# A hybrid decoder step in one launch: scores ahead of the transposes, a free bank for the second item, stores moved to another queue, dummy activations ahead of table changes

## Chip, cores and metric

The kernel runs on the 8 NeuronCores of one Trainium2 chip, as one launch of the same program with other data on each core. The metric is the device time of the slowest core, in microseconds. Before the change it is 624.1 us, the median of two runs. All arithmetic is fp32.

## The reference, cut

Two layers work on 512 prompt tokens and on 8 sequences of 4 sampled tokens. Layer 0 is a state-space layer with a GLU, then a ConvFFN, then a gated per-layer embedding. K and V are made once behind it. Layer 1 is sliding-window attention over them, then again a ConvFFN and an embedding.

```python
def _window_attention(xn, k_blk, v_blk, bias, mask, w_q, q_norm, sinks, w_o):
    q = _rmsnorm((xn @ w_q).reshape(...), q_norm)              # 16 heads of 64, 4 K/V heads
    s = jnp.einsum('nbtkrd,nbskd->nbkrts', q, k_blk) * HEAD_DIM ** -0.5
    s = s + bias                                               # T5 relative bias
    s = jnp.where(mask, s, -jnp.inf)
    m = jnp.maximum(jnp.max(s, axis=-1, keepdims=True), sink)
    pr = jnp.exp(s - m)
    w = pr / (jnp.sum(pr, axis=-1, keepdims=True) + jnp.exp(sink - m))
    o = jnp.einsum('nbkrts,nbskd->nbtkrd', w, v_blk)
    return o.reshape(n, l, N_HEADS * HEAD_DIM) @ w_o

def _conv_ffn(xn, buf, w_up, conv_w, conv_b, w_down):
    ext = jnp.concatenate([buf, xn @ w_up], axis=1)
    c = conv_b + sum(ext[:, k:k + l] * conv_w[k] for k in range(3))
    gate, val = jnp.split(c, 2, axis=-1)
    return (silu(gate) * val) @ w_down, ext[:, l:]
```

## The kernel before

**Tiling.** Each core owns 64 prompt tokens (and what lies ahead of them: 200 columns in layer 0, 70 in layer 1, four of them sampled tokens) and one sampled sequence. Activations stand as features by tokens, 128 rows to a chunk, 8 chunks (`HX`, normed `XN`, which is `Z`). All synchronization is written by hand with semaphores; each engine runs one list of instructions in order.

**Weights.** `UNITS` is the order of 94 weight units of 1 MB: glu, ffn(0), ple(0), wk, wv, four wq, four wo, ffn(1), ple(1). They go through `W`, a ring of 16 slots. SP loads unit u (L293) into the slot of unit u - 16 once PE has signalled its last use of that one. Units 62 to 67 so follow wk, wv and wq; unit 68 is the first that waits for wo(0).

**Norms.** For a norm, ACT squares four pairs of chunks (`squares(s, b, l)`, L1025, b from 0 to 3); PE sums each pair with a matmul of ones (`norm_sums`, L686); ACT takes the root (`root`, L1029, function Sqrt); DVE inverts (L1439) and scales the chunks into `XN`; then PE goes on. Sqrt, Sigmoid, Silu, Exp and Gelu need different tables on ACT; Square, Copy and Identity run with any. The table load (ACT_TABLE_LOAD) is put in automatically ahead of the first activation that needs it. Squares 2 and 3 wait for the sums of the pair two before, since `SQ` has two buffers, and for DVE's update of `HX`.

**Heads.** Behind the norm for K and V, PE makes K (bank 0), V (bank 1) and Q in two halves (banks 2 and 3). `head(h)` norms them per head: ACT squares (L1101) and takes the root (L1105), DVE inverts (L1500) and scales into `KN` (h = 0) or `QN` (h = 1, 2), and raises `head_done`.

**Attention.** There are 9 items: eight groups of two heads of the core's 66 prompt rows, and as number 4 (`MID`) one item for the sampled tokens of all heads. Item n goes through:

- PE `scores(n)`: into banks 2*(n%2) and one more (L832; the sampled item L826), signal `att_scored`. From n = 2 on it waits for `att_max` of item n - 2, which frees the banks. The sampled item waits for `QS`, copied by POOL (L495) behind `head_done` 3.
- DVE `maxima(n)`: adds the bias into `PB` with the row maximum (L1516), then the negated maximum with the sink (L1175, L1522), signal `att_neg`.
- ACT `exps(n)`: Exp with row sums (L1128, L1130), signal `att_exp`.
- DVE `sums_of(n)`: the sum, its reciprocal and `DREC`, a diagonal matrix of it (L1528 to L1531), signal `att_probs`.
- PE `turn_probs(n)`: transposes and scales at once, `PB` by `DREC`, into bank 4 + n%2 (L850; sampled L844), signal `att_turned`.
- ACT `take_turned(n)`: copies to `PTS`, signal `att_pt`. It stands behind `exps(n + 1)`.
- PE `values(n)`: `PTS` with V (L868) into banks 6 and 7, signal `att_out`.

PE's loop is turn_probs(n), scores(n + 2), values(n - 1). DVE's order is head(0), head(1), maxima(0), head(2), then maxima(n + 1), sums_of(n). `warm(n, bank)` issues n matmuls of 408 columns whose result nobody reads (L530); each shows as two records in the profile. Behind attention ACT copies the result to `OT`, and PE multiplies with wo (L669, out of `OT`).

**Stores.** The five outputs of K and V (`vt_out` twice, `vw_out`, `kn_out`, `kw_out`) are issued by ACT (L917) behind head(2) and ahead of item 0's exps.

Of the kernel before, what the change touches and what calls it, by code (L numbers as in the profile page):

```python
# [120 lines left out]
def build(nc, wall, xs, uz, hx, lam, bmat, gq, cmat, h0, consts, vec, cpar, mask, kmask, past, pt, kct, vcache, ktrows,  # L121
          vrows, snk, snks, rb, rbs, oh, bias_rows, y_out, fs_out, vs_out, tails_out, kn_out, vt_out, kw_out, vw_out):
    with ExitStack() as ctx:
# [27 lines left out]
        ONES = perm("ONES", [P, P])  # L151
        EPSB = perm("EPSB", [P, 1])
        VEC = perm("VEC", [P, V_N])
        CP = perm("CP", [P, 2, 4, 2 * FC])
# [124 lines left out]
        def group_of(n):  # L279

            return None if n == MID else n - (n > MID)

        def maxed(n):

            return 2 * (n + 1) - (n >= MID)
# [5 lines left out]
        def _(sp):  # L291
# [46 lines left out]
            for t0 in range(0, NP1, COPIES):  # L338
                n = min(COPIES, NP1 - t0)
                load(BIAS[t0:t0 + n, :, 0:KEYS], window(t0, n, 0, KEYS), "bias_in")  # L340
            for u in range(RING, len(UNITS)):
                unit(u)
        BIAS_DMAS = -(-NP1 // COPIES)

# [158 lines left out]
        def _(pe):  # L503
# [312 lines left out]
            def scores(n):  # L816
                g, bank = group_of(n), 2 * (n % 2)
                if n >= 2:

                    pe.wait_ge(sem("att_max"), maxed(n - 2))  # L820
                if g is None:
                    pe.wait_ge(sem("qs_ready"), 1)
                    for at0, cols in ((0, WIN), (WIN, NT1)):
                        for kh in range(KVH):
                            keys = KCT[:, kh // 2, :] if at0 == 0 else KN[:, kh // 2, NT0 - NT1:NT0]
                            last = mm(BK[32 * kh:32 * kh + 32, bank, at0:at0 + cols], QS[:, kh, :], keys, start=True, stop=True,  # L826
                                      skip_group_check=True)
                else:

                    pe.wait_ge(sem("head_done"), 3 if n else 2)  # L830
                    for a in range(2):
                        last = mm(BK[0:NP1, bank + a, 0:KEYS], QN[rows_of(a), g, 0:NP1], KN[rows_of(a), g // 4, 2:NP0], start=True, stop=True,  # L832
                                  skip_group_check=True)
                last.then_inc(sem("att_scored"), 1)
# [38 lines left out]
            pe.wait_ge(sem("att_in"), 80)  # L873
            pe.wait_ge(sem("v_done"), 1)
            scores(0)
            scores(1)
            warm(4, 7)
            for n in range(ITEMS):
                turn_probs(n)
                if n + 2 < ITEMS:  # L880
                    scores(n + 2)
                if n:
                    values(n - 1)
# [25 lines left out]
        def _(act):  # L909
# [6 lines left out]
            def store(dst, src):  # L916
                act.dma_start(dst, src).then_inc(sem("out_done"), 16)  # L917
                outs[0] += 16

            act.wait_ge(sem("ones_set"), 1)  # L920
# [111 lines left out]
            for i in range(4):  # L1032
                act.wait_ge(sem("glu_made"), 2 * i + 1)
                if i >= 2:
                    act.wait_ge(sem("h_done"), i - 1)
                for v in range(2):
                    col = V_BGLU + KC + 2 * i + v
                    last = A(SG[:, i % 2, v, :], BK[:, 2 * i % 4, NT0 * v:NT0 * v + NT0], ACT.Sigmoid, bias=VEC[:, col:col + 1])
                last.then_inc(sem("sig_made"), 1)
                if i:  # L1040
                    squares(0, i - 1, 0)
            squares(0, 3, 0)
            root(0, 7, 0)
# [32 lines left out]
            def ple(l):  # L1076
                s, nt = (1, 4)[l], NTL[l]
                for b in range(4):
                    squares(s, b, l)
# [3 lines left out]
                for i in range(4):  # L1083
# [4 lines left out]
                    if i and l == 0:  # L1088
                        squares(s + 1, i - 1, l)
                if l == 0:  # L1090
                    squares(s + 1, 3, l)

# [19 lines left out]
            head(2)  # L1112
            act.wait_ge(sem("v_done"), 1)
            store(vt_out[0:P, :], VTOK[:, 0, :])
            store(vt_out[P:P + NT1, :], VTOK[0:NT1, 1, :])
            store(vw_out[WIN - STEPS:WIN, :], VTOK[NP1:NT1, 1, :])
            store(kn_out, KN[:])
            store(kw_out[:, :, WIN - STEPS:WIN], KN[:, :, NP0:NT0])

# [26 lines left out]
            for n in range(ITEMS + 1):  # L1146
# [4 lines left out]
                if n == MID + 3:  # L1151
                    take_out(0)
            take_out(1)
            for b in range(4):
                squares(3, b, 1)
# [6 lines left out]
            act.wait_ge(sem("rows_out"), 16)  # L1162
            act.wait_ge(sem("out_done"), outs[0])


        @block.vector
        def _(dve):
# [335 lines left out]
            def maxima(n):  # L1503

                g, m, bank = group_of(n), SM[:, n % 3], 2 * (n % 2)
                dve.wait_ge(sem("att_scored"), n + 1)
# [6 lines left out]
                else:  # L1513
                    for a in range(2):
                        head_n = 8 * (g // 4) + 4 * a + g % 4
                        nc.vector.tensor_tensor_reduce(out=PB[0:NP1, n % 3, a, 0:KEYS], in0=BK[0:NP1, bank + a, 0:KEYS],  # L1516
                                                       in1=BIAS[:, head_n, :], scale=1.0, scalar=NEG, op0=A_, op1=ALU.max,
# [20 lines left out]
            maxima(0)  # L1538
            head(2)
            for n in range(ITEMS):  # L1540
                if n + 1 < ITEMS:
                    maxima(n + 1)
                sums_of(n)
            for b in range(4):
                if b < 2:
# [182 lines left out]
```

## Time and profile before

| | |
|---|---|
| Median of two runs | 624.1 us (621.15 and 627.05) |
| The profiled execution | 627.61 us |
| Its span, slowest core (core 4) | 625.8 us |
| Spans of the 8 cores | 611.0 to 625.8 us |
| Mean granted TensorE clock, core 4 | 0.891 |
| PE busy | 529.4 us (85% of the span) |
| DVE, ACT, POOL busy | 250.3, 169.6, 109.2 us |
| DMA | 109.90 MB, mean 176 GB/s |

A span runs from a core's first to its last instruction. The profiled execution's own time is 1.8 us longer than the span. PE, PEld, DVE, ACT, POOL and SP are the engines (PEld is PE's weight load, which overlaps its matmuls; SPq and ACTq stand for DMA issues of these engines). The granted clock is a share of 2.4 GHz. Waits are put down to the instruction that released them; "issue" is time in which an engine waited for nothing that the profile shows. Modelled ends of matmuls overlap the next one's start a little.

### The profile page before, as it was taken

Reading aid. Unit: us, or ns where it says so; the run is one execution under the profiler, and the core shown is the slowest. Engines: PE = TensorE matmul, PEld = TensorE weight load, DVE = VectorE, ACT = ScalarE, POOL = GpSimd, SP = SyncE. Lnnn points to the kernel's source line nnn. Section 1 sums busy time; section 2 is a strip of 40 time slices with the busy share of each in tenths; the row PEclk is TensorE's granted clock in tenths of the full one; section 3 lists DMA queues with packets and bytes.
Section 4 is the critical chain, followed back from the end, with each engine's and each line's share of the span. In section 5 each row is a group of like instructions: output and inputs, shape, how many; then the busy total and the mean of one; then the engine's idle time right before and its main releaser. Section 6 shows DMA issues by size and latency. Waiting matters only on the chain. (4 is left out here: it accounts for less than half of the span.)

```text
span 625.8 us, 14357 instructions; the slowest of 8 cores (611.0 to 625.8 us)
## 1 busy us (share of the span) xinstructions
PE 529.4 (85%) x6254; PEld 480.5 (77%) x6254; DVE 250.3 (40%) x661; ACT 169.6 (27%) x471; POOL 109.2 (17%) x221
## 2 busy tenths in 40 slices
PE   0385667999999999999999989999767896687896
PEld 0144456778998999999999989988446786677895
DVE  6969999553113321222222252432633041222231
ACT  2434222272102422211222222121333052222340
POOL 1799996000000000000000040000000000000000
PEclk9996857699999999999999997999775798887887
DMA  8922000002999999755555553443900479999101
GB/s 177 336 80 42 2 2 1 3 2 87 313 341 294 336 336 338 286 201 202 203 185 192 188 189 121 159 184 132 299 1 2 163 246 327 338 333 298 56 9 20
DMA packets 20507, 109.90 MB, mean 176 GB/s; under 512 B 4700, under 2 KB 7465, under 8 KB 8154
## 3 DMA queue, kind: packets, MB, share of 16 engines
q1 hardware_dynamic: 17552, 107.38, 51.0%
q10 hardware_dynamic: 2892, 1.60, 1.3%
q8 instruction: 49, 0.80, 0.5%
q14 instruction: 14, 0.11, 0.1%
HBM read 107.63 MB, written 1.60 MB: 175 GB/s over the span
## 5 line engine op out<-in xcount | busy, mean ns | idle before, releaser
L669 PE MATMUL BK<-Z,W 128*64 128x70 f32 (+1 forms) x2752 | 249.8, 279 | 13.0 <-issue 12.8
L669 PEld LDWEIGHTS BK<-Z,W 128*64 128x64 f32 (+1 forms) x2752 | 245.4, 168 | 16.2 <-issue 16.0
L1175 DVE SCALAR_TENSOR_TENSOR CB<-EB,CP,CB 128x202 f32<-128x202 f32 (+1 forms) x176 | 61.6, 392 | 193.6 <-ACT CB L1071 192.2
L669 PE MATMUL BK<-AB,W 128*64 128x70 f32 (+1 forms) x1056 | 93.8, 281 | 10.4 <-issue 6.1
L669 PEld LDWEIGHTS BK<-AB,W 128*64 128x64 f32 (+1 forms) x1056 | 90.5, 173 | 11.3 <-issue 11.3
L914 ACT ACTIVATE EB<-BK 128x392 f32<-128x392 f32 (+1 forms) x88 | 20.1, 281 | 196.5 <-PE BK L669 196.5
L476 POOL TENSOR_SCALAR TAILS<-EB 128x8 f32<-128x8 f32 x44 | 9.0, 205 | 339.5 <-ACT EB L914 339.5
L1071 ACT ACTIVATE CB<-EB,CP 128x202 f32<-128x202 f32 (+1 forms) x88 | 39.3, 494 | 1.5
L513 PE MATMUL BK<-UZ 128*128 128x512 f32 x24 | 12.9, 704 | 25.8 <-DMA UZ<-uz 25.8
L530 PE MATMUL BK<-CON,ONES 128*128 128x408 f32 x72 | 34.1, 597 | 0.0
L513 PEld LDWEIGHTS BK<-UZ 128*128 128x128 f32 x24 | 5.4, 231 | 32.5 <-issue 32.5
L601 PEld LDWEIGHTS BK<-U,KBD 128*128 128x128 f32 x128 | 21.8, 236 | 1.6 <-issue 1.4
L601 PE MATMUL BK<-U,KBD 128*128 128x182 f32 (+7 forms) x128 | 22.5, 340 | 0.0
L545 PE MATMUL BK<-CON,PC 128*128 128x128 f32 x64 | 12.8, 351 | 10.1 <-ACT PC L914 9.0
L985 ACT ACTIVATE KBD<-BK,CON 128x128 f32<-128x128 f32 x64 | 17.2, 402 | 12.6 <-PE BK L565 12.6
L1025 ACT ACTIVATE SQ<-HX 128x400 f32<-128x400 f32 (+1 forms) x20 | 8.7, 448 | 42.2 <-DVE HX L1475 17.5
L1175 DVE SCALAR_TENSOR_TENSOR TMP<-BK,VEC,SG 128x200 f32<-128x200 f32 x8 | 3.0, 422 | 41.9 <-PE BK L669 41.9
L530 PEld LDWEIGHTS BK<-CON,ONES 128*128 128x128 f32 x72 | 13.7, 214 | 7.5 <-issue 6.6
L545 PEld LDWEIGHTS BK<-CON,PC 128*128 128x128 f32 x64 | 9.4, 182 | 12.8 <-issue 11.4
L619 PEld LDWEIGHTS BK<-CA,HSV 64*32 64x32 f32 x256 | 4.3, 124 | 18.7 <-DVE HSV L1397 15.7
L619 PE MATMUL BK<-CA,HSV 64*32 64x128 f32 x256 | 7.0, 328 | 12.6 <-DVE HSV L1397 12.6
L406 POOL TENSOR_TENSOR TAB<-CA,PR 128x256 f32<-128x256 f32 (+2 forms) x16 | 17.6, 1119 | 0.5
(230 smaller groups left out, 589.1 us busy)
## 6 DMA issues: line engine op xcount, KB each, us to landing
W<-wall SPq DMA_DIRECT2D x94, 1024.0 KB, 7.7
XS<-xs SPq DMA_DIRECT2D x2, 1040.0 KB
UZ<-uz SPq DMA_DIRECT2D x1, 2080.0 KB, 21.3
HX<-hx SPq DMA_DIRECT2D x1, 832.0 KB, 24.7
BIAS<-bias_rows SPq DMA_DIRECT2D x4, 194.0 KB
BC<-bmat SPq DMA_DIRECT2D x1, 512.0 KB, 15.2
CC<-cmat SPq DMA_DIRECT2D x1, 512.0 KB, 22.7
PT<-pt SPq DMA_DIRECT2D x1, 400.0 KB, 11.2
```

The source lines that it names most:

```text
L406: last = G.tensor_tensor(tab[k], src[o ^ k], PR[:, row + k, pairs].unsqueeze(2).to_broadcast([P, nq, n]), ALU.mult)
L476: G.tensor_scalar(TAILS[:, l, FC * u + 2 * j:FC * u + 2 * j + 2], src, 1.0, 1.0, ALU.mult, ALU.mult).then_inc(sem("tails_set"), 1)
L513: mm(BK[:, 3, :], tokens[:, P * n:P * n + P], tokens[:, 256 * n:256 * n + 512], start=True, stop=True)
L530: mm(BK[:, bank, 0:C_PERM], ONES[:], CON[:, 0:C_PERM], start=True, stop=True)
L545: last = tr(BK[:, turn_bank(n), at0:at0 + P], PC[:, 2 * n + q, r].rearrange("p j c -> p (j c)"), IDN)
L601: last = mm(ybank(f)[:, :, t:CH], KBD[:, f % 2, t].rearrange("p b c -> p (b c)"), u[:, :, 0:CH - t], start=t == 0, stop=False, skip_group_ ...
L619: last = mm(BK[32 * q:32 * q + 32, 2 + a, 0:P], HSV[rows, f % 2, r, q, :], CA[rows, r, FQ * f + q, 1:CH + 1, :].rearrange("p t c -> p (t c)"),
L669: last = mm(BK[c:c + n, bank, at0:at0 + nt], w[:, c:c + n], x, start=start, stop=stop, skip_group_check=True)
L914: return A(out, in_, ACT.Copy, **kw)
L985: last = A(KBD[:, f % 2, :, b, :], src, ACT.Copy, scale=CON[:, C_KM + b:C_KM + b + 1])
L1071: A(CB[:, s_, u, v, 0:np_ + 6], EB[:, s_, u, v, 2:np_ + 8], ACT.Identity, bias=CP[:, l, 0, ch:ch + 1], scale=CP[:, l, 3, ch:ch + 1]).then_ ...
L1175: return nc.vector.scalar_tensor_tensor(out=out, in0=in0, scalar=scalar, in1=in1, op0=op0, op1=op1)
```

## The change

1. PE's attention loop becomes scores(n + 2), turn_probs(n), values(n - 1).
2. Item 1 writes its second half to bank 7 and not to bank 3 (`score_bank`), and it and item 2 wait for `head_done` 2 only. Items from 3 on wait for 3. DVE does head(2) behind maxima(1) and sums_of(0).
3. The warming matmuls are spread: three ahead of scores(0), one ahead of scores(1), three behind it, all on bank 4, in place of four behind scores(1) on bank 7.
4. The five stores move from ACT to SP, between the loads of unit 67 and unit 68. ACT's last wait counts them.
5. `primed(f)` is an activation of one element per partition into `JUNK`, with function f, so that the table load comes there. It is called with Sqrt ahead of the fourth squares of the norm behind glu, ahead of the first squares in both ple, ahead of the fourth squares of the norm for K and V, and ahead of the first squares behind attention; with Exp behind head(2).

```diff
+        def score_bank(n, a):
+            return 7 if n == 1 and a else 2 * (n % 2) + a
@@ SP
-            for u in range(RING, len(UNITS)):
+            for u in range(RING, AT[("wo", 0)] + RING):
                 unit(u)
+            sp.wait_ge(sem("v_done"), 1)
+            sp.wait_ge(sem("head_done"), 1)
+            for dst, src in ((vt_out[0:P, :], VTOK[:, 0, :]), (vt_out[P:P + NT1, :], VTOK[0:NT1, 1, :]),
+                             (vw_out[WIN - STEPS:WIN, :], VTOK[NP1:NT1, 1, :]), (kn_out, KN[:]),
+                             (kw_out[:, :, WIN - STEPS:WIN], KN[:, :, NP0:NT0])):
+                sp.dma_start(dst, src).then_inc(sem("out_done"), 16)
+            for u in range(AT[("wo", 0)] + RING, len(UNITS)):
+                unit(u)
@@ PE
-                    pe.wait_ge(sem("head_done"), 3 if n else 2)
+                    pe.wait_ge(sem("head_done"), 3 if n >= 3 else 2)
@@ PE
+            warm(3, 4)
             scores(0)
+            warm(1, 4)
             scores(1)
-            warm(4, 7)
+            warm(3, 4)
             for n in range(ITEMS):
-                turn_probs(n)
                 if n + 2 < ITEMS:
                     scores(n + 2)
+                turn_probs(n)
                 if n:
                     values(n - 1)
@@ ACT
+            def primed(f):
+                A(JUNK[:], EPSB[:], f)
@@ ACT, behind the GLU
+            primed(ACT.Sqrt)
             squares(0, 3, 0)
             root(0, 7, 0)
@@ ACT, ple
             def ple(l):
+                primed(ACT.Sqrt)
                 for b in range(4):
                     squares(s, b, l)
...
                 if l == 0:
+                    primed(ACT.Sqrt)
                     squares(s + 1, 3, l)
@@ ACT, heads
             head(2)
-            act.wait_ge(sem("v_done"), 1)
-            store(vt_out[0:P, :], VTOK[:, 0, :])
...
-            store(kw_out[:, :, WIN - STEPS:WIN], KN[:, :, NP0:NT0])
+            primed(ACT.Exp)
@@ ACT, behind attention
             take_out(1)
+            primed(ACT.Sqrt)
             for b in range(4):
                 squares(3, b, 1)
@@ DVE
             maxima(0)
-            head(2)
             for n in range(ITEMS):
                 if n + 1 < ITEMS:
                     maxima(n + 1)
                 sums_of(n)
+                if n == 0:
+                    head(2)
```

## Rows read from the trace of the kernel before

**Rows 1.** The page's head: span, instructions, spans of the cores
```profile
span 625.8 us, 14357 instructions; the slowest of 8 cores (611.0 to 625.8 us)
```

**Rows 2.** Windows of core 4: from:to, length, busy time of engines, PE clock, DMA
```profile
454.60:460.80 6.20, 3.05 (x33) 2.15 (x32) 2.97 (x18) 2.67 (x12) 0.00 (x0) 0.99 0.00 0
460.80:486.00 25.20, 19.92 (x156) 15.46 (x156) 7.75 (x46) 8.80 (x42) 0.00 (x0) 0.50 0.01 2
516.50:582.00 65.50, 46.66 (x1197) 45.08 (x1194) 14.52 (x62) 14.91 (x54) 4.34 (x24) 0.80 0.95 321
582.00:601.00 19.00, 19.00 (x536) 19.00 (x534) 6.56 (x28) 7.46 (x27) 1.85 (x10) 0.81 0.02 5
```

**Rows 3.** Timeline of PE, attention's start: start us, us, what, [idle before <-releaser]
```profile
444.68 0.55 PE L832 MATMUL BK<-KN,QN 64*66 64x194 f32 x4
448.86 0.92 PE L832 MATMUL BK<-KN,QN 64*66 64x194 f32 x4 [3.63 <-DVE QN L1175]
449.71 5.07 PE L530 MATMUL BK<-CON,ONES 128*128 128x408 f32 x8
...
457.62 0.90 PE L850 MATMUL BK<-DREC,PB 66*128 66x66 f32 x8 [1.72 <-DVE DREC L1531]
...
458.92 0.45 PE L868 MATMUL BK<-PTS,VTOK 128*64 128x66 f32 x8
460.81 1.54 PE L850 MATMUL BK<-DREC,PB 66*128 66x66 f32 x8 [1.43 <-DVE DREC L1531]
```

**Rows 4.** Timeline of DVE, same stretch: maxima(0), head(2), end of sums_of(0)
```profile
445.42 0.35 DVE L1516 CUSTOM_DVE_ANT_0 PB<-BK,BIAS 66x194 f32<-66x194 f32 x1 [1.02 <-PE BK L832]
...
446.29 0.16 DVE L1522 TENSOR_TENSOR SM<-SM,SNK 66x2 f32<-66x2 f32 x1
446.37 1.89 DVE L1500 RECIPROCAL HR<-HR 128x280 f32<-128x280 f32 x1
...
451.21 0.29 DVE L1531 TENSOR_TENSOR DREC<-CON,SM 66x132 f32<-66x132 f32 x1
```

**Rows 5.** Timeline of ACT, same stretch: the first stores, the Exp table
```profile
444.79 2.04 ACTq L917 DMA_DIRECT2D vt_out<-VTOK  x2
...
448.42 1.28 ACT L1128 ACT_TABLE_LOAD   x1 [3.14 <-issue]
```

**Rows 6.** Timeline of PE, attention's end and the first wo matmuls
```profile
481.18 1.54 PE L850 MATMUL BK<-DREC,PB 66*128 66x66 f32 x8 [1.17 <-DVE DREC L1531]
482.65 0.71 PE L868 MATMUL BK<-PTS,VTOK 128*64 128x66 f32 x8
483.29 1.57 PE L850 MATMUL BK<-DREC,PB 66*128 66x66 f32 x8
...
487.69 9.18 PE L669 MATMUL BK<-OT,W 128*64 128x70 f32 x235
```

**Rows 7.** Waits: who <- for whom: us in total, times, longest us
```profile
ACT SQ L1025 <- DVE HX L1475: 17.5, 2, 14.3
...
ACT SQ L1025 <- DVE HX L1551: 12.6, 1, 12.6
```

**Rows 8.** Timeline: the norms ahead of ffn(0) and ahead of K and V
```profile
194.15 0.96 ACT L1025 ACTIVATE SQ<-HX 128x400 f32<-128x400 f32 x2 [5.68 <-PE BK L686]
194.74 1.62 PE L686 MATMUL BK<-SQ,ONES 128*128 128x200 f32 x8 [0.28 <-ACT SQ L1025]
195.13 1.28 ACT L1029 ACT_TABLE_LOAD   x1
196.42 0.43 ACT L1029 ACTIVATE RSTD<-BK,EPSB 128x200 f32<-128x200 f32 x1
...
416.78 0.54 ACT L1025 ACTIVATE SQ<-HX 128x400 f32<-128x400 f32 x1 [0.47 <-DVE HX L1484]
...
418.63 0.43 ACT L1029 ACTIVATE RSTD<-BK,EPSB 128x200 f32<-128x200 f32 x1
```

**Rows 9.** Waits of PE from 500 to 620
```profile
PE BK L669 <- issue: 18.8, 10, 2.3
```

More of the change, by code:

```diff
@@ L152, in build @@
         EPSB = perm("EPSB", [P, 1])
+        JUNK = perm("JUNK", [P, 1])
         VEC = perm("VEC", [P, V_N])
@@ L340, in _ @@
                 load(BIAS[t0:t0 + n, :, 0:KEYS], window(t0, n, 0, KEYS), "bias_in")
-            for u in range(RING, len(UNITS)):
+            for u in range(RING, AT[("wo", 0)] + RING):
                 unit(u)
+            sp.wait_ge(sem("v_done"), 1)
[6 more added lines that the diff above has]
+                unit(u)
+        SP_STORES = 5
         BIAS_DMAS = -(-NP1 // COPIES)
@@ L816, in scores @@
             def scores(n):
-                g, bank = group_of(n), 2 * (n % 2)
+                g, bank = group_of(n), score_bank(n, 0)
                 if n >= 2:
@@ L828, in scores @@
                 else:
-                    pe.wait_ge(sem("head_done"), 3 if n else 2)
+                    pe.wait_ge(sem("head_done"), 3 if n >= 3 else 2)
                     for a in range(2):
-                        last = mm(BK[0:NP1, bank + a, 0:KEYS], QN[rows_of(a), g, 0:NP1], KN[rows_of(a), g // 4, 2:NP0], start=True, stop=True,
+                        last = mm(BK[0:NP1, score_bank(n, a), 0:KEYS], QN[rows_of(a), g, 0:NP1], KN[rows_of(a), g // 4, 2:NP0], start=True, stop=True,
                                   skip_group_check=True)
@@ L1112, in _ @@
             head(2)
-            act.wait_ge(sem("v_done"), 1)
-            store(vt_out[0:P, :], VTOK[:, 0, :])
-            store(vt_out[P:P + NT1, :], VTOK[0:NT1, 1, :])
-            store(vw_out[WIN - STEPS:WIN, :], VTOK[NP1:NT1, 1, :])
-            store(kn_out, KN[:])
-            store(kw_out[:, :, WIN - STEPS:WIN], KN[:, :, NP0:NT0])
+            primed(ACT.Exp)
             def exps(n):
@@ L1162, in _ @@
             act.wait_ge(sem("rows_out"), 16)
-            act.wait_ge(sem("out_done"), outs[0])
+            act.wait_ge(sem("out_done"), outs[0] + 16 * SP_STORES)
         @block.vector
@@ L1503, in maxima @@
             def maxima(n):
-                g, m, bank = group_of(n), SM[:, n % 3], 2 * (n % 2)
+                g, m, bank = group_of(n), SM[:, n % 3], score_bank(n, 0)
                 dve.wait_ge(sem("att_scored"), n + 1)
@@ L1515, in maxima @@
                         head_n = 8 * (g // 4) + 4 * a + g % 4
-                        nc.vector.tensor_tensor_reduce(out=PB[0:NP1, n % 3, a, 0:KEYS], in0=BK[0:NP1, bank + a, 0:KEYS],
+                        nc.vector.tensor_tensor_reduce(out=PB[0:NP1, n % 3, a, 0:KEYS], in0=BK[0:NP1, score_bank(n, a), 0:KEYS],
                                                        in1=BIAS[:, head_n, :], scale=1.0, scalar=NEG, op0=A_, op1=ALU.max,
```

## The prediction

> **What bounds the kernel now.** I read the page's head first, then the windows, then the timeline of PE, DVE and ACT through the attention stage, then the waits. The slowest core spans 625.8 us and the fastest 611.0 [rows 1]. The profiled execution took 627.61 us, 1.8 us more than its span and 3.5 us more than 624.1, the median of two runs (621.15 and 627.05). I make the sum on that execution and take it off the median.
>
> PE is nearly always busy outside attention, so a stage that starts earlier ends earlier, unless a transfer holds it. Attention is the loose part. From 454.6 to 460.8 PE is busy 3.05 of 6.2 us at a granted clock of 0.99 (the 2.4 GHz level). From 460.8 to 486.0 it is busy 19.9 of 25.2 us at 0.50 (the 1.2 GHz level) [rows 2]. The reader is to see a ring of waits: turn_probs(n) is followed on PE by scores(n+2), DVE's maxima(n+2) wait for these scores, sums_of(n+1) stands behind the maxima on DVE, and turn_probs(n+1) waits for it. PE idles 1.72 and 1.43 us before two of the turns, waiting for DREC, at a distance of 3.19 us from turn to turn (457.62 to 460.81) [rows 3].
>
> The stage also starts badly. scores(1) waits 3.63 us for head(2), because its second half would land in bank 3, where Q still stands. Then four warming matmuls hold PE for 5 us from 449.71, although DREC(0) is ready at 451.50 [rows 3, 4]. ACT issues five stores and loads the Exp table only at 448.42, while maxima(0) were done at about 446.45 [rows 4, 5].
>
> **The start of attention after the change.** Six warming matmul records come ahead of scores(0). Eight took 5.07 us, mostly at the half level, so 0.63 each; at the full level, which PE held up to 447, I take half of it, 0.33, and 2.0 us for six (below: 0, if they fit into an idle stretch; above: 3.8 us at the half level). scores(0) moves from 444.68 to 446.7 [rows 3]. DVE starts 0.74 us behind scores and needs 1.03 us up to the negated maximum: 448.5 [rows 4]. scores(1) now goes to banks 2 and 7 and waits for no head; with one warming matmul ahead it is there at about 448.5, so DVE is free until 449.6 for maxima(1). The stores have left ACT. The Exp load (1.28 us) runs at 445.3 to 446.6, hidden by the wait for the maxima. From ACT's start on item 0 to the end of DREC(0) it took 449.70 to 451.50, 1.80 us [rows 4, 5], so DREC(0) is there at 450.3. Now head(2) follows on DVE, 2.4 us (446.37 to the 448.8 at which scores(1) was released) [rows 3, 4]: 452.75. Then maxima(2) and sums_of(1), 1.03 and 0.67 us: DREC(1) at 454.45, turn_probs(1) at 454.5. Before it started at 457.62: a lead of 3.1 us.
>
> What the moved wait holds: scores(3) waits for head_done 3, and behind it on PE stand turn_probs(1) and values(0). Neither could run before 454.4 anyway, so this wait costs nothing. POOL's four copies for the sampled item start on head_done 3 too; scores(4) wants them at about 456.6, two microseconds after they can be done.
>
> **The loop.** With scores(n+2) ahead of turn_probs(n), the maxima of the next item run while PE turns this one, and the ring is cut. What remains is the slowest engine. DVE needs 1.70 us an item. PE needs, at the half level, 1.47 us for a turn (481.18 to 482.65), 0.64 for values (482.65 to 483.29) [rows 6] and 0.85 for scores (448.86 to 449.71) [rows 3], 2.96 in all; at the full level turn and scores together are 1.30 us (457.62 to 458.92), so about 1.75 with values. Which level is the main choice. Between 450.2 and 456, PE has only scores(2), turn 0, scores(3), turn 1 and values(0) to do, about 3.6 us of small work in 5.8. In the kernel before it fell to half at 460.8 after just such a stretch, busy 3.05 of 6.2, and small matmuls did not raise it again up to 486.0 although busy for four fifths [rows 2]. So I take half from 454 on. From turn 1 to turn 8 PE runs seven turns, seven values and five scores: 10.3 + 4.5 + 4.25 = 19.0 us. turn_probs(8) starts at 454.5 + 19.0 = 473.5, before at 483.29 [rows 6]: **9.8 us gained**. The tail from that turn to the first wo matmul, 4.40 us (483.29 to 487.69), stays, with its warming. Bounds: 8 us, if scores(0) comes at the half level or the loop has gaps of 0.2 us an item; 11.5 us, if the clock falls two items later.
>
> The page TensorE: Matmul & The Clock Gate of the Trainium skill (Part 1) says that the clock falls after the engine has stood idle and comes back once it has been kept busy. By that rule the denser loop would not fall, which is the first rival; the fall at 460.8 with idle pieces of at most 1.72 us speaks against it [rows 2, 3].
>
> **The dummies for Sqrt.** Each is a table load of 1.28 us and an ACTIVATE of about 0.2. There are five. Two stand where ACT idles 14.3 and 3.2 us for the end of ffn, one where it idles 12.6 us for wo [rows 7]: hidden. What they save is small, since the next Sqrt waited for PE's sums anyway. Two stand between the third and the fourth squares, and these I price as losses. In the norm ahead of ffn(0) ACT does the two squares back to back (194.15 to 195.11), loads until 196.41 and takes the root at 196.42 [rows 8]. After: third square to 194.63, load and dummy to 196.1, fourth square to 196.6, PE's sums about 1.0 us, root at 197.6: **1.2 us lost**. In the norm ahead of K and V the third square ends at 416.31 (0.47 before the fourth) and the fourth starts at 416.78; with load and dummy it starts at 417.8 and the root comes at 419.4 instead of 418.63: **0.75 us lost** [rows 8]. The 1.0 us for the sums is bounded by 1.3 (fourth square's end at 417.32 to the root) and by the 0.8 that four matmul records of this form need (eight took 1.62). Below nothing: if ACT's wait were longer on other cores, both losses are zero. Together 1.9 us, between 0 and 3.
>
> The Trainium skill (ScalarE: Activation LUTs, What ACT_TABLE_LOAD costs) prices a switch at some 2.66 us with its drain; the rows show 1.29 from load to ACTIVATE (195.13 to 196.42) [rows 8]. By the page the two exposed loads would cost 2.8 us more, an estimate, and the time would be 619.1.
>
> **The stores.** On SP they stand behind the load of the last wq slot and ahead of unit 68, which waits for wo anyway. Their two semaphores are set before 444. Nothing is queued behind them that could start before 478. They cost nothing; without that cover it would be at most the 3.6 us that issuing them took on ACT (444.79 to 448.42) [rows 5].
>
> **Behind attention.** ffn(1) has PE idle 18.8 us in ten pieces [rows 9] while DMA is 0.95 busy, and DMA is done at 582 [rows 2]. The weights from unit 68 on are released by wo, so their stream starts earlier by the same amount, and the end keeps its distance: the gain reaches it.
>
> Sum: 9.8 less 1.9 is 7.9 us; the profiled execution would come to 619.7, the median to **616.2 us**, 1.3% less.
>
> **Rivals.**
> 1. PE keeps the full level through the loop (chance 0.10). For it: the loop would leave PE no idle piece of a microsecond. Against it: rows 2. The loop would run by PE and DVE at 1.75 us an item, turn 8 at 454.5 + 12.3 = 466.8, 16.5 us earlier, and the tail half as long, 2.2 more: 624.1 - 16.5 - 2.2 + 1.9 = 607.3.
> 2. On the other side: the gain does not get past ffn(1), because the weight stream and not PE sets its end, and the losses of the two norms remain: 626.0 (0.07). For it: DMA 0.95 busy and PE's 18.8 us of idle. Against it: DMA is idle (0.02) from 582 to 601 with PE busy throughout. It decides only if the last unit lands later than PE wants it, which needs a stream some 30 us later.
> 3. The ring is cut but the wait for the sampled item's copies takes its place: scores(4), now ahead of turn_probs(2), holds PE until POOL is done. It has 2 us of slack; a POOL late by 6 us would give 620 (0.05).
>
> **How the numbers follow.** Forecast 0.78, rivals 0.10, 0.07 and 0.05. The forecast's own range: gain 8 to 11.5, losses 0 to 3, and 1.5 us for the spread of runs, that is 612 to 621. To leave out no more than 2 in 10, 610 to 621. About 2% is what a measurement can tell from no change here (the runs before lie 0.9% apart). Faster by over 2% is below 611.6: the first rival and the forecast's lower edge, 0.16. Slower by over 2% needs 636.6, which no case gives: 0.03. Within 2%: 0.81.
>
> **What would show it.** Right: turn_probs(1) about 3 us earlier relative to head(1); turns 3 us apart in the loop at clock 0.50, with no PE idle for DREC; ACT's root of the two norms 1.2 and 0.75 us later against the end of the matmuls ahead; the Exp load hidden; distance from wo to the end unchanged within 2 us. Wrong: turns 1.8 us apart at 1.00 (rival 1), a longer tail (rival 2), PE waiting for QS (rival 3).

## The result: slower, because pairs of cores fall to a lower clock in ffn(0)

| | before | after |
|---|---|---|
| Median (lowest, highest, executions) | 627.23 us (621.15, 636.41, 10) | 644.41 us (636.9, 659.1, 11) |
| Ratio | | 1.026, 95% interval 1.0176 to 1.0344: slower, by 2% or more not settled |
| Spans of the 8 cores in the profile | 611.0 to 625.8 us | 604.5 to 650.4 us |

The forecast was 616.2 us in a range of 610 to 621. The time lies 28 us above it and outside the range. A ratio compares only executions in which neither half of the chip was clearly slower than the other, here three of the changed kernel, and a fallen pair (see below) can be in them too.

The page of the changed kernel, of core 2, which ended last (head; the granted clock in 40 slices; the chain of waits by engine):

```profile
span 650.4 us, 14376 instructions; the slowest of 8 cores (604.5 to 650.4 us)
...
PEclk9997868999998888888888899888887588878899
...
PE 32%; issue 3%; DVE 1%; ACT 0%; ACTq 0%
```

The chain names no new wait: it is PE, on its own matmuls. What is new stands in the clock row, where a long run of eights takes the middle of the span. The spans and clocks by core say whose it is:

```profile
core 0: 609.2 us, clock 0.928
core 1: 604.5 us, clock 0.925
core 2: 650.4 us, clock 0.852
core 3: 646.0 us, clock 0.854
core 4: 641.1 us, clock 0.855
core 5: 637.7 us, clock 0.864
core 6: 605.2 us, clock 0.935
core 7: 606.8 us, clock 0.929
```

Four cores end at 604.5 to 609.2 us, faster than any core before [rows 1]. The other four end some 30 to 45 us later, and they are two pairs of neighbours. The windows of core 0 and core 2 (from:to, length, PE busy, PE clock, DMA share, GB/s) show the place:

```profile
core 0: us, PE busy (x), PEclk, DMA share, GB/s
206.00:368.00 162.00, 162.00 (x960) 1.00 0.69 245
...
core 2: us, PE busy (x), PEclk, DMA share, GB/s
206.00:368.00 162.00, 162.00 (x792) 0.81 0.60 210
```

Both cores are busy for all of the 162 us, but core 2 gets through 792 matmul records in it and core 0 through 960. The ratio is 0.825, and the granted clock is 0.81 against 1.00. The end of ffn(0) in the timeline of PE, on core 0 and then on core 2:

```profile
377.65 7.33 PE L684 MATMUL BK<-AB,W 128*128 128x200 f32 x32 [4.09 <-DVE AB L1487]
```

```profile
350.07 13.30 PE L684 MATMUL BK<-Z,W 128*128 128x200 f32 x64
...
369.72 10.99 PE L684 MATMUL BK<-Z,W 128*128 128x200 f32 x64
...
406.46 7.23 PE L684 MATMUL BK<-AB,W 128*128 128x200 f32 x32 [4.09 <-DVE AB L1487]
```

Core 2's sets of 64 take 13.30 us up to about 370 and 10.99 from then on. So it stands at the lower level, whose exact value in the records is 0.8125, from 206 us, 7 us into ffn(0), to about 370 and is back at the full level with ffn(0) unfinished. The same last unit, behind the same wait of 4.09 us, comes 28.8 us later than on core 0. By the level it should be 30: 162 us at 0.8125 do the work of 132. **Some 30 us are lost.** Below, a pair that does this is said to have fallen in ffn(0). It can be told without a profile by its span: 634 us or more with the new attention, 645 or more with the old one (undisturbed pairs end near 608 and 621). In the 20 profiles of this case the span and the clock in ffn(0) agree for all 80 pairs, and each fall in ffn(0) lasts 159 to 164 us. By this rule 25 of 52 pairs fell in the 13 executions of the changed kernel whose spans are on record (11 of them are in the median), and 0 of 40 in the ten of the kernel before. One pair is enough, as the slowest core is the metric.

The part that the prediction was about went nearly as forecast. Timeline of PE on core 0, which did not fall, of the kernel before and then of the changed one (start us, us, what, [idle before <-releaser]); the first row is the last head matmul:

```profile
442.94 0.74 PE L783 MATMUL BK<-HS,CON 128*128 128x280 f32 x2 [0.50 <-ACT HS L1101]
443.60 0.55 PE L832 MATMUL BK<-KN,QN 64*66 64x194 f32 x4
...
456.56 1.57 PE L850 MATMUL BK<-DREC,PB 66*128 66x66 f32 x8 [1.72 <-DVE DREC L1531]
...
483.27 1.57 PE L850 MATMUL BK<-DREC,PB 66*128 66x66 f32 x8
...
487.67 2.60 PE L669 MATMUL BK<-OT,W 128*64 128x70 f32 x40
```

```profile
444.45 0.74 PE L798 MATMUL BK<-HS,CON 128*128 128x280 f32 x2 [0.50 <-ACT HS L1124]
...
447.17 0.55 PE L847 MATMUL BK<-KN,QN 64*66 64x194 f32 x4
...
453.27 0.55 PE L847 MATMUL BK<-KN,QN 64*66 64x194 f32 x4 [0.64 <-DVE QN L1194]
454.74 0.90 PE L865 MATMUL BK<-DREC,PB 66*128 66x66 f32 x8 [0.91 <-DVE DREC L1550]
...
456.43 1.25 PE L865 MATMUL BK<-DREC,PB 66*128 66x66 f32 x8
...
459.09 1.57 PE L865 MATMUL BK<-DREC,PB 66*128 66x66 f32 x8
...
472.32 1.57 PE L865 MATMUL BK<-DREC,PB 66*128 66x66 f32 x8
...
476.72 1.55 PE L684 MATMUL BK<-OT,W 128*64 128x70 f32 x22
```

These answer to [rows 3, 6]. From the last head matmul to turn_probs(1) it took 13.62 us before and 10.29 after, from there to turn_probs(8) 26.71 and 17.58, and from there to the first wo matmul 4.40 both times. No turn behind the second waits for DREC. ACT on the same core, at the norm ahead of ffn(0), the norm of K and V, and the start of attention:

```profile
193.64 0.54 ACT L1045 ACTIVATE SQ<-HX 128x400 f32<-128x400 f32 x1 [5.68 <-PE BK L701]
194.19 1.28 ACT L938 ACT_TABLE_LOAD   x1
...
195.59 0.52 ACT L1045 ACTIVATE SQ<-HX 128x400 f32<-128x400 f32 x1
197.15 0.43 ACT L1049 ACTIVATE RSTD<-BK,EPSB 128x200 f32<-128x200 f32 x1 [1.03 <-PE BK L701]
...
415.57 0.54 ACT L1045 ACTIVATE SQ<-HX 128x400 f32<-128x400 f32 x1 [0.23 <-PE BK L701]
...
419.08 0.43 ACT L1049 ACTIVATE RSTD<-BK,EPSB 128x200 f32<-128x200 f32 x1 [1.03 <-PE BK L701]
...
445.74 1.28 ACT L938 ACT_TABLE_LOAD   x1
```

Answering to [rows 8], the root comes 3.51 us after the third square's start in both norms; before it was 2.27 and 2.86. And on PE, ahead of ffn(0):

```profile
196.17 0.94 PE L701 MATMUL BK<-SQ,ONES 128*128 128x200 f32 x4 [1.00 <-ACT SQ L1045]
...
200.09 1.08 PE L684 MATMUL BK<-Z,W 128*128 128x200 f32 x5 [0.22 <-DVE Z L1194]
```

The idle piece of 1.00 us is new. It was the price that the prediction gave this dummy, and it ends 4 us ahead of ffn(0).

### The profile page after: what moved, and what is told of

Its sections match the earlier page's. It is cut to its first block and busy times, and to the rows that moved or that the text cites. A ratio compares the mean times of both kernels' runs of the same rounds, so it can differ in the third digit from the quotient of the medians.

```text
span 650.4 us, 14376 instructions; the slowest of 8 cores (604.5 to 650.4 us)
## 1 busy us (share of the span) xinstructions
PE 564.1 (87%) x6260; PEld 513.4 (79%) x6260; DVE 249.9 (38%) x661; ACT 169.9 (26%) x477; POOL 109.1 (17%) x221
## 5 line engine op out<-in xcount | busy, mean ns | idle before, releaser
L684 PE MATMUL BK<-Z,W 128*64 128x70 f32 (+1 forms) x2752 | 272.4, 288 | 14.6 <-issue 14.6
L684 PEld LDWEIGHTS BK<-Z,W 128*64 128x64 f32 (+1 forms) x2752 | 268.4, 175 | 14.5 <-issue 14.4
L684 PE MATMUL BK<-AB,W 128*64 128x70 f32 (+1 forms) x1056 | 100.1, 286 | 8.1 <-DVE AB L1487 4.7
L684 PEld LDWEIGHTS BK<-AB,W 128*64 128x64 f32 (+1 forms) x1056 | 96.9, 175 | 12.2 <-issue 12.2
L545 PE MATMUL BK<-CON,ONES 128*128 128x408 f32 x78 | 37.8, 608 | 0.0
L616 PEld LDWEIGHTS BK<-U,KBD 128*128 128x128 f32 x128 | 19.5, 213 | 1.6 <-issue 1.4
L616 PE MATMUL BK<-U,KBD 128*128 128x182 f32 (+7 forms) x128 | 20.2, 316 | 0.0
L701 PEld LDWEIGHTS BK<-SQ,ONES 128*128 128x128 f32 x80 | 13.9, 210 | 5.0 <-ACT SQ L1045 3.5
```

Source lines behind the costliest of these rows:

```text
L545: mm(BK[:, bank, 0:C_PERM], ONES[:], CON[:, 0:C_PERM], start=True, stop=True)
L616: last = mm(ybank(f)[:, :, t:CH], KBD[:, f % 2, t].rearrange("p b c -> p (b c)"), u[:, :, 0:CH - t], start=t == 0, stop=False, skip_group_ ...
L684: last = mm(BK[c:c + n, bank, at0:at0 + nt], w[:, c:c + n], x, start=start, stop=stop, skip_group_check=True)
L701: last = mm(BK[:, bank, 0:nt], ONES[:], SQ[:, b % 2, v, 0:nt], start=b == 0 and v == 0, stop=b == 3 and v == 1, skip_group_check=True)
```

## The experiments

**Theory A:** the Sqrt dummy behind the GLU delays ffn(0) and leaves PE idle ahead of it, and that makes pairs fall. Its rivals: the table load itself does it; the denser attention does it (through the execution before); the falls are the chip's own and the change has no part in them. Eighteen runs of eleven kernels were made on four chips. Since falling pairs are the effect looked for, the median of all executions and the count of fallen pairs stand beside the ratio, which is formed as above. Where no ratio is given, none could be formed.

| kernel | chip | median us (lowest, highest, executions) | ratio to before | fallen pairs |
|---|---|---|---|---|
| before | 5 | 638.27 (628.42, 665.88, 11) | | 7 of 44 |
| a_no_sqrt | 5 | 648.2 (618.51, 676.64, 8) | | 8 of 32 |
| b_glu | 5 | 664.85 (653.46, 676.54, 8) | 1.041 (1.031 to 1.052) | 18 of 32 |
| b_hole | 5 | 667.69 (663.45, 690.72, 8) | | 25 of 32 |
| before | 3 | 630.92 (624.3, 682.16, 23) | | 11 of 92 |
| b_glu_fill | 3 | 631.63 (626.38, 654.88, 12) | 1.001 (0.996 to 1.007) | 6 of 48 |
| b_kv | 3 | 640.84 (622.91, 676.5, 14) | 0.998 (0.993 to 1.003) | 8 of 56 |
| a_no_glu | 3 | 614.79 (610.54, 617.08, 6) | 0.978 (0.973 to 0.984) | 0 of 24 |
| after_again | 3 | 616.95 (613.37, 641.12, 7) | 0.981 (0.976 to 0.986) | 1 of 28 |
| before | 5 | 662.34 (631.63, 692.19, 11) | | 11 of 44 |
| after_3 | 5 | 654.1 (646.43, 666.62, 6) | | 16 of 24 |
| a_fill | 5 | 656.24 (625.72, 665.35, 6) | | 10 of 24 |
| a_no_mid | 5 | 643.01 (618.44, 654.09, 7) | 0.976 (0.969 to 0.984) | 5 of 28 |
| b_glu_2 | 5 | 664.64 (657.09, 673.37, 7) | 1.053 (1.041 to 1.065) | 14 of 28 |
| before | 12 | 628.13 (623.41, 682.5, 17) | | 7 of 68 |
| a_best | 12 | 611.53 (610.72, 638.63, 6) | 0.976 (0.972 to 0.980) | 1 of 24 |
| a_dense | 12 | 617.19 (613.21, 639.21, 7) | 0.982 (0.978 to 0.987) | 3 of 28 |
| after_4 | 12 | 612.47 (611.38, 638.45, 6) | 0.978 (0.974 to 0.981) | 1 of 24 |
| b_glu_fill_2 | 12 | 626.63 (624.44, 684.63, 12) | 1.000 (0.996 to 1.004) | 4 of 48 |
| before | 2 | 649.73 (635.3, 666.17, 11) | | 7 of 44 |
| a_best_2 | 2 | 626.38 (623.68, 662.08, 6) | 0.983 (0.979 to 0.987) | 2 of 24 |
| after_5 | 2 | 654.33 (644.13, 668.37, 8) | 1.020 (1.003 to 1.036) | 22 of 32 |
| b_glu_3 | 2 | 665.63 (657.54, 668.25, 6) | 1.039 (1.027 to 1.051) | 17 of 24 |

### Which part does it: the dummies alone, and the change without them

a_no_sqrt is the change without any Sqrt dummy, at all four places; the Exp dummy stays:

```diff
-            primed(ACT.Sqrt)
             squares(0, 3, 0)
@@ ple, for K and V, and behind attention likewise
```

> The changed kernel without its four Sqrt dummies; the Exp dummy, the loop order, the warming and the stores stay. Theory A (the hole that the dummy ahead of the fourth squares leaves on PE, 1.0 us in front of ffn(0), is what makes pairs of cores run ffn(0) at a granted clock of 0.8125): no core falls to 0.8125 around 206 us; undisturbed cores some 11 us below the kernel before plus the 1.1 and 0.75 us of the two norms, so 600 to 608 us, and the slowest core at 612 to 620. Theory B (the denser attention stage makes the chip as a whole draw more, and pairs fall to 0.8125 whatever the dummies do): 640 to 655 us as with the whole change, with pairs at 0.86 from 160 to 386.

b_glu is the kernel before with only the dummy behind the GLU:

```diff
+            primed(ACT.Sqrt)
             squares(0, 3, 0)
             root(0, 7, 0)
```

> The kernel before with one dummy alone: Sqrt ahead of the fourth squares of the norm behind glu. Theory A: this alone makes pairs fall to 0.8125 near 206 us, and the time goes to 640 to 650 us. Theory B: 1.2 us more than before, 626 to 630, with no more falls near 206 us than the kernel before has.

b_hole is the kernel before with the same delay made by three copies to PSUM banks that nobody reads, and no table load there:

```diff
+            for x in range(3):
+                copy(BK[:, 4 + x, 0:408], CON[:, 0:408])
             squares(0, 3, 0)
             root(0, 7, 0)
```

> The kernel before with three Copy activations (about 1.4 us, no table load) at the place of that dummy, into idle PSUM banks. If the hole on PE is the cause and not the table load, it does what the dummy does: 640 to 650 us (theory A). If the dummy acts only through its own 1.2 us: 626 to 630 us.

On this chip one dummy alone costs the kernel before 4%: 18 of 32 pairs fell under b_glu, 7 of 44 in the kernel before beside it. Both b_glu and b_hole came out dearer than the 640 to 650 us expected. The profile of b_hole has the delay (ACT on core 2), the idle piece (PE on core 4), and three of its four pairs at the lower level (windows of core 2; cores 3 to 7 had 0.81 in the same stretch too):

```profile
193.35 1.36 ACT L914 ACTIVATE BK<-CON 128x408 f32<-128x408 f32 x3
```

```profile
192.63 0.94 PE L686 MATMUL BK<-SQ,ONES 128*128 128x200 f32 x4 [0.78 <-ACT SQ L1025]
```

```profile
213.00:367.00 154.00, 154.00 (x753) 0.81 0.58 202
```

With 25 of 32 pairs fallen and no table load at that place, it is **the delay and not the table load**. a_no_sqrt missed its 612 to 620 us: it took 648.2, as 7 of its 8 executions had a fallen pair. But its 8 of 32 pairs are about the rate of the kernel before (18 of 88 over both sessions on this chip), and its undisturbed cores ended at 600 to 610 us. The one fallen pair in its profile, cores 6 and 7, had stood at the lower level in glu already, ahead of every place of a Sqrt dummy (window of core 6), and fell again in ffn(0) only at about 217 us:

```profile
150.00:190.00 40.00, 40.00 (x257) 0.81 0.91 296
```

So the lower level comes without the dummy too. What the delay adds are falls that begin between 204 and 212 us: 17 of the 19 falls in ffn(0) in the profiles do, all in kernels with the delay. Where the falls of the kernel before begin is not known, as its only profile has none in ffn(0).

### Another chip, and the other dummies

b_glu_fill gives PE two warming units to do in the new idle piece; b_kv is the kernel before with only the dummy of the K/V norm; a_no_glu is the change less the GLU dummy; after_again is the whole change.

```diff
 # b_glu_fill, PE, on top of b_glu
             for b in range(4):
+                if b == 3:
+                    warm(2, 4)
                 norm_sums(0, b, 7, NT0)
 # b_kv, ACT
+                    primed(ACT.Sqrt)
                     squares(s + 1, 3, l)
 # a_no_glu, ACT
-            primed(ACT.Sqrt)
             squares(0, 3, 0)
```

> The kernel before with the dummy behind glu, and on PE two warming matmuls (four records, some 1.3 us) ahead of the fourth pair of sums of that norm, where PE otherwise idles 1.0 us. The 1.2 us of delay stays, the hole on PE goes. Theory A1 (PE's idle piece just ahead of ffn(0) makes a pair fall to 0.8125): pairs fall near 206 us as rarely as in the kernel before, slowest core 625 to 640 us. Theory A2 (the longer distance between the dense end of glu and the dense start of ffn(0) does it, filled or not): as b_glu, 653 to 676 us with two or three of the four pairs fallen.

> The kernel before with one dummy alone: Sqrt ahead of the fourth squares of the norm for K and V. Theory A1 or A2: ffn(0) is untouched, so falls near 206 us are as frequent as before; this dummy leaves a hole of 1.0 us at 417 us, where the time behind it is less dense: at most a few falls near 415 to 425 us. Time 0.75 us over the kernel before. If any dummy does harm, whatever it stands in front of, it is slower by 15 us or more.

> The whole change less the one dummy behind glu. Theory A: falls near 206 us become rarer than in the whole change; undisturbed cores 600 to 612 us; median below that of the whole change by 5 us or more. Theory B (the denser attention stage does it): no different from the whole change run beside it.

> The whole change, on the same chip as the three others. Undisturbed cores 603 to 614 us, pairs that fell near 206 us 630 to 655, two of the four pairs fallen in a run. Theory A puts it above a_no_glu, theory B level with it.

On chip 3 the whole change ran in 616.95 us and 2% below the kernel before; 1 of its 28 pairs fell. That is a miss for theory A as it stood, which had the dummy make pairs fall on any chip and a_no_glu faster by 5 us or more. So b_glu_fill's 6 of 48 prove nothing: on this chip the dummy does no harm that the filling could undo. b_kv can't be told from before, which agrees with the 0.65 us that the rows give its dummy. a_no_glu lies 2.2 us below after_again, with overlapping intervals; 1.2 us was the price read from the rows.

### Back on the first chip

a_fill is the whole change with the same two warming units; a_no_mid leaves out both dummies that stand between the third and the fourth squares; after_3 and b_glu_2 repeat the change and b_glu.

> The whole change once more, on the chip of the three others. Falls to 0.8125 near 206 us differed by chip (none to one pair in a run on one, two on another): either 614 to 618 us with undisturbed cores, or 636 to 659 with one to three pairs fallen.

> The whole change with two warming matmuls on PE ahead of the fourth pair of sums of the norm behind glu, so that PE does not idle there; the delay of 1.1 us stays. On a chip where the whole change falls: theory A1 (the idle piece) expects no more falls than a_no_mid, 612 to 622 us; theory A2 (the distance in time) and B (attention) expect what after_3 has. On a chip where nothing falls: level with after_3 within 1 us.

> The whole change less the two dummies between third and fourth squares; those in ple, behind attention and for Exp stay. The two norms give back 1.1 and 0.75 us: 612 to 615 us undisturbed. Theory A: falls near 206 us as rare as in the kernel before. Theory B: as frequent as in after_3.

> The kernel before with the dummy behind glu alone, once more. Theory A: where after_3 falls, this falls as often, two to three pairs in a run, 650 to 676 us; theory B: only as often as the kernel before.

Here the falls are back, with the same code: 16 of 24 pairs under the change, 5 of 28 without the two dummies, and 14 of 28 under b_glu_2. The medians say less here, as 11 of 44 pairs fell in the kernel before too: 662.34 us for it, 664.64 for b_glu_2, 654.1 for after_3. The ratio of b_glu_2 rests on one execution of it. With a_no_mid the attention is as dense as in the change, so the denser attention is out. In a_fill PE works through the idle piece, and ffn(0) starts as late as in the change (PE on core 4):

```profile
195.22 1.53 PE L545 MATMUL BK<-CON,ONES 128*128 128x408 f32 x4
196.59 0.84 PE L701 MATMUL BK<-SQ,ONES 128*128 128x200 f32 x4
...
200.41 3.79 PE L684 MATMUL BK<-Z,W 128*128 128x200 f32 x21 [0.22 <-DVE Z L1196]
```

10 of 24 fell: fewer than 16, more than 5 of 28, and the median of 656.24 us is no better than that of after_3. Too few to say whether the idle piece or the time counts; it may be both.

### The dummy one square earlier

Ahead of the third squares ACT waits 5.68 us for PE anyway, behind the last Sigmoid. a_best puts both mid dummies there:

```diff
                 last.then_inc(sem("sig_made"), 1)
+                if i == 3:
+                    primed(ACT.Sqrt)
                 if i:
                     squares(0, i - 1, 0)
-            primed(ACT.Sqrt)
             squares(0, 3, 0)
@@ the norm for K and V
+                    if i == 3 and l == 0:
+                        primed(ACT.Sqrt)
                     if i and l == 0:
                         squares(s + 1, i - 1, l)
                 if l == 0:
-                    primed(ACT.Sqrt)
                     squares(s + 1, 3, l)
```

> The whole change with the two Sqrt dummies that stood between the third and the fourth squares placed one square earlier, ahead of the third squares. Theory A (the dummy behind glu delays the dense start of ffn(0) and leaves an idle piece on PE, and that makes pairs of cores fall to 0.8125): ahead of the third squares ScalarE waits for the glu product anyway, so the 1.28 us load is hidden or moves the last root by at most 0.3 us, PE's 1.0 us wait ahead of the last norm sums shrinks to the 0.5 us or less of before, pairs fall in ffn(0) as rarely as in the kernel before (about 1 in 5 or fewer), and undisturbed cores end at 602 to 612: 614 to 625 us in undisturbed executions, ratio to before 0.975 to 0.985. Rival B (the pairs fall because of anything else in the change, the denser attention of the execution before among it): as after_4, two pairs in five or more fallen, 640 to 655 us.

a_dense keeps PE at 408-column matmuls besides:

```diff
 # PE, on top of a_best
             for b in range(4):
+                if b >= 2:
+                    warm(1, 4)
                 norm_sums(0, b, 7, NT0)
-            (the rows matmuls, moved behind ffn(0)'s first unit)
-            warm(1)
+            warm(5)
```

> a_best with PE kept at 408-column matmuls from the glu product to ffn(0): the rows matmuls (120 short ones) go behind the first glu unit, five warming matmuls stand in their place, and one warming matmul of four chunks stands ahead of each of the last two norm sums. Theory A1 (what counts is how idle or thin PE's stream is ahead of the dense start): no more pairs fall than in a_best, probably fewer, 612 to 625 us. Theory A2 (what counts is the time from dense stretch to dense stretch, or the extra matmuls are only more load): pairs fall as in a_best or more often, and the time is 0 to 3 us above a_best's where none falls.

> The whole change once more, beside a_best on the same chip. On a chip that lets pairs fall: two pairs in five or more at 0.8125 from 5 to 9 us into ffn(0), 640 to 655 us, ratio to before 0.99 to 1.03. On a chip that doesn't: 615 to 618 us, ratio 0.98.

> The kernel before with the dummy behind glu and two warming units of four chunks ahead of the last norm sums, so that PE has work in the 1.0 us it would wait. A1 (the idle piece counts): as before, ratio 0.995 to 1.01, one pair in five fallen. A2 (the delay of ffn(0) counts, whatever fills it): two pairs in five or more fallen, 655 to 665 us, ratio 1.03 to 1.05 as b_glu on the chip that lets pairs fall.

The profile of a_best (core 0, ACT and then PE) shows the load inside the old wait, the root 2.25 us behind the start of the third squares (2.27 in the kernel before), and the sums of the norm in one piece of sixteen records with no idle time:

```profile
187.72 1.28 ACT L938 ACT_TABLE_LOAD   x1
...
193.11 1.21 ACT L1045 ACTIVATE SQ<-HX 128x400 f32<-128x400 f32 x2 [3.89 <-PE BK L701]
195.36 0.43 ACT L1049 ACTIVATE RSTD<-BK,EPSB 128x200 f32<-128x200 f32 x1 [1.03 <-PE BK L701]
```

```profile
192.17 3.15 PE L701 MATMUL BK<-SQ,ONES 128*128 128x200 f32 x16
...
198.30 4.97 PE L684 MATMUL BK<-Z,W 128*128 128x200 f32 x28 [0.22 <-DVE Z L1196]
```

From the first sums on PE to ffn(0) it is 6.1 us here, 7.7 in the change (192.42 to 200.09, core 0) and 6.4 in the kernel before (190.14 to 196.57). But chip 12 is again one that lets few pairs fall under any of the kernels. a_best is equal to after_4. a_dense is 5.7 us slower than a_best by the medians with no fewer falls, outside the 0 to 3 us expected: more warming buys nothing there. b_glu_fill_2, with 4 of 48, proves as little as b_glu_fill did. So the decisive pair ran once more, on chip 2:

> The whole change with its two mid Sqrt dummies one square earlier, again. Its first profile has the load at 187.7 us inside ScalarE's wait for norm sums and ffn(0) starting at 198.3 us. Theory A (the delay ahead of ffn(0) makes pairs fall): on a chip that lets them fall, one pair in five or fewer, 615 to 635 us, and clearly below after_5. Rival B (a chip that lets pairs fall lets them fall under the whole change wherever the dummy stands): as after_5, two pairs in five or more. On a chip that doesn't let them fall: 611 to 616 us, equal to after_5 within 0.5%.

> The whole change once more. Theory A: on a chip that lets pairs fall, two pairs in five or more at 0.8125 in ffn(0), 640 to 660 us. On one that doesn't: 611 to 618 us, ratio 0.975 to 0.985.

> The kernel before with the dummy behind glu alone. On a chip that lets pairs fall, ratio 1.03 to 1.06 as twice before. On one that doesn't, only the delay itself, 1.2 us: ratio 1.000 to 1.004. A rival for that chip: it loses 3% there too, and it is the rest of the change that spares it.

This chip does let pairs fall, and the three lie apart as theory A has it: 22 of 32 pairs under the change, 17 of 24 under b_glu_3, 2 of 24 under a_best_2. Windows of core 2 of the three, in that order (from:to, length, PE busy, PE clock, DMA share, GB/s):

```profile
213.00:367.00 154.00, 154.00 (x752) 0.81 0.64 205
```

```profile
213.00:367.00 154.00, 154.00 (x752) 0.81 0.56 195
```

```profile
213.00:367.00 154.00, 154.00 (x913) 1.00 0.68 240
```

The traces settle one more rival. The delay also takes more cores to the 1.2 GHz level for about 3 us near the start of ffn(0), as on core 2 of the changed kernel:

```profile
198.00:201.00 3.00, 3.00 (x8) 0.51 1.12 150
```

In the nine profiles with the delay and nothing to fill it, 37 of 72 cores show 0.50 there; in the three filled ones 6 of 24; in the eight without the delay 7 of 64. It might be the climb back from it that makes pairs fall. But in after_5 no core shows it and three pairs fall, and in after_4 four cores show it and none falls. So it is a small loss of its own and not the cause.

**a_best beats the kernel before on both chips:** 626.38 us against 649.73 on chip 2 (0.983, 0.979 to 0.987), and 611.53 against 628.13 on chip 12 (0.976). It beats the change, with 654.33, on chip 2 only. On chip 2 it still has falls elsewhere: two cores of its profile stood at 0.81 in the stretch of ple and the K/V norm, three pairs in ffn(1); those cost up to 14 us (622.9 us on core 6 against 608.2 on core 3).

## Why the prediction was wrong

**The start of attention: right.** Forecast: scores(0) 2.0 us later, turn_probs(1) 3.1 us earlier. Measured on core 0, from the last head matmul: scores(0) 2.06 us later (0.66 and 2.72), turn_probs(1) 3.33 earlier. scores(3) waited 0.64 us for head(2), which cost nothing. The Exp load lies in ACT's wait at 445.74, where 445.3 was forecast.

**The loop: right in kind, 1.4 us better.** 17.58 us from turn 1 to turn 8, forecast 19.0. From turn 3 on each turn of a prompt item takes 1.57 us, which is the 1.2 GHz level; the turn at 456.43 still took 1.25. Windows of core 0 of the changed kernel (from:to, length, PE busy, PE clock, DMA share, GB/s):

```profile
456.00:458.00 2.00, 2.00 (x33) 0.70 0.00 0
458.00:473.50 15.50, 15.50 (x113) 0.50 0.00 1
```

From 454 to 456 the clock was 1.00, so PE fell at about 456.8, 2.8 us later than the forecast had it. Ahead of the fall its idle pieces were 0.64 and 0.91 us, and behind it PE was busy for all of 15.5 us and stayed at 0.50, so rival 1 is out. The rule of the Trainium skill (TensorE: Matmul & The Clock Gate, Part 1), that the clock falls after idle time and comes back once the engine has been kept busy, would have it rise again in this loop; the measurement decides. From the loop's last turn to wo it was 4.40 us, as before.

**The Sqrt dummies: right as delays.** Root against third square: 3.51 less 2.27 is 1.24 us (forecast 1.2), and 3.51 less 2.86 is 0.65 us (forecast 0.75). The load is 1.28 us long and its ACTIVATE starts 1.30 us after it began, not 2.66. (The sum by that figure, 619.1 in the prediction, should read 619.0.)

**Behind attention: right on undisturbed cores.** On core 0 wo started at 476.72 and the core ended at 609.2, 132.5 us later. In the kernel before, the same core started wo at 487.67 and ended at 621.6, 133.9 us later. The gain passes ffn(1); rival 2 is out, and no matmul of the sampled item waited for QS, so rival 3 is too.

**The step that failed** is the one that prices the dummy behind the GLU at "1.2 us lost" and nothing more, and with it the sentence that over 636.6 us is a time "which no case gives". On two of the chips, and in the session of the result, this delay comes with a fall of about half of the pairs or more to 0.8125 in ffn(0), at 30 us for the slowest core. 616 plus 30 is 646; 644.41 was measured; that it is so close is in part luck, as the cores without a fall ended at 604.5 to 609.2 us and not near 616. Rows of the kernel before had that level in them, and the prediction did not ask what it was: core 4 is at 0.80 and 0.81 in the windows from 516.5 to 601 [rows 2], neither of the levels that the argument used. That it might take a pair in the longest dense stage too, with up to 30 us at stake, was in reach. That a fall lasts some 162 us, and that a delay of 1.2 us would bring it on, was in no row.

Where pairs don't fall the forecast was low in gain: 2% on both such chips, where 1.3% was forecast. That chip 3 gave 616.95 us, 0.8 from the forecast, is luck: the kernel before took 630.92 there and not 624.1, and the change took off 14 us and not 7.9. On core 0 the stretch from the last head matmul to wo shrank from 44.73 us (442.94 to 487.67) to 32.27 (444.45 to 476.72), 12.5 us where 9.8 was forecast. Of these 2.7 us more, 1.4 are the loop's and 0.2 the start's, and 1.0 is the core's own: before the change its loop took 26.71 us, that of core 4, which the forecast went by, 25.67 (457.62 to 483.29, [rows 3, 6]). The rest of the 14 and 15.7 us between the medians was not traced.

## What to carry to other kernels

A delay just ahead of the longest dense stage can cost far more than itself, so put added work where its engine already waits: here one square earlier, at no cost in code. Look at the granted clock of every core before costing anything, take a level that the sum doesn't use as a warning, and give it a case of its own in the chances. Before calling such a change good or bad, time it on more than one chip: the same program was 2% faster on two chips and up to 2% slower on a third; on a fourth its median lay 1% below that of the kernel before, and in the session of the result it was 2.6% slower.

## What was not expected of the hardware

- TensorE's granted clock has a value of 0.8125 beside full and half (2.4 and 1.2 GHz). The Trainium skill (TensorE: Matmul & The Clock Gate, Part 1) states a peak-current limit that takes a whole die to 13/16 some 5 to 20 us after a third core starts dense matmuls, and holds it while the load lasts. Level and delay agree: 0.8125 from 206 us on on core 2, with ffn(0) begun between 198.8 and 200.1 us on the eight cores. The extent does not: pairs of cores fell (2 and 3, 4 and 5), while cores 0 and 1 of the same die ran ffn(0) at 1.00, and core 2 was back at full at about 370 us with some 40 us of ffn(0)'s work still to do. All eight cores were dense in glu too, and ran it at 1.00 from 150 to 190 us. Here the measurement decides.
- Chips differ in it: 16 of 24, 22 of 32 against 1 of 28, 1 of 24 pairs under the same program. Chip 5 let pairs fall in both of its sessions; the other chips had one session each, so chip and session are not told apart.
- Shown by a_best_2 against after_5, and by b_hole and b_glu against before, is that on chips that let pairs fall the delay ahead of ffn(0) brings more falls on. Why about 1.2 us do, and whether by PE's idle time, by the longer stretch of thin work, or by how the eight cores come into the dense stage together, stays open.
